# Two of four weight sums of a pair made by accumulating transfers instead of VectorE additions

**Profiler page.** One profiled execution on the slowest core, in us unless ns is written; L12 is line 12 of the kernel. 1 busy time (PEld: TensorE's weight loads), 2 busy tenths in 40 slices (PEclk: granted clock), 3 DMA queues, 4 the chain that ended last, 5 costly groups with the idle time before them and its releaser, 6 DMA issues.

```text
span 2342.8 us, 45364 instructions
## 1 busy us (share of the span) xinstructions
PE 2279.4 (97%) x18578; PEld 2180.6 (93%) x18578; DVE 1570.1 (67%) x2829; ACT 965.6 (41%) x2091; POOL 342.8 (15%) x388
## 2 busy tenths in 40 slices
PE   8999999999998999999999999999999999899999
PEld 6999999978887999999999999998788889899999
DVE  5588858666667756667575666757566678988643
ACT  4222232455566422223342222334555564455523
POOL 0000002321103400001220000123211146101000
PEclk9999999999999999999999999999999999999999
DMA  8355645422223145445524544551333331433332
GB/s 277 110 171 172 178 125 167 124 71 83 79 74 100 37 127 153 139 139 155 145 63 127 153 137 140 156 149 38 110 109 104 91 91 37 118 107 92 110 111 71
DMA packets 392797, 277.65 MB, mean 119 GB/s; under 512 B 11136, under 2 KB 349856, under 8 KB 392592
## 3 DMA queue, kind: packets, MB, share of 16 engines
q1 hardware_dynamic: 385792, 254.77, 37.7%
q0 software_dynamic: 6800, 19.99, 2.9%
HBM read 263.48 MB, written 12.81 MB: 118 GB/s over the span
## 4 chain that ended last, share of the span: by engine, by line
PE 85%; DVE 9%; issue 3%; ACT 2%; DMA 1%; SPq 0%; POOL 0%; DVEq 0%; ACTq 0%; POOLq 0%
PE lin L1231 55%; PE lin L1585 10%; PE lin L1427 6%; PE lin L1251 2%; PE ps_s L1639 2%; PE ps_o L1720 2%; DVE acc L2479 1%; PE ps_t L1661 1%; PE ps_s L1427 1%; DVE w_lo L2378 1%; DMA raw<-in_ffn_w_down 1%; PE ps_t L1608 1%; DVE h_lo L2596 1%; PE ps_s L1307 1%; DVE x L2570 1%
## 5 line engine op out<-in xcount | busy, mean ns | idle before, releaser
L2378 DVE TENSOR_TENSOR w_lo<-raw,w_hi 128x1024 fp32r<-128x1024 f32 (+1 forms) x272 | 334.3, 1232 | 206.3 <-ACT w_hi L1835 205.3
L1231 PE MATMUL lin<-h_hi,w_hi 128*128 128x272 f32 x2128 | 461.3, 290 | 8.1 <-DVE w_lo L2378 5.3
L1231 PE MATMUL lin<-h_hi,w_lo 128*128 128x272 f32 x2128 | 458.6, 289 | 0.0
L1231 PE MATMUL lin<-h_lo,w_hi 128*128 128x272 f32 x2128 | 456.8, 288 | 0.0
L1835 ACT ACTIVATE w_hi<-raw 128x1024 fp32r<-128x1024 f32 (+1 forms) x272 | 280.0, 1037 | 210.3 <-DMA raw<-in_ffn_w_down 161.4
L1231 PEld LDWEIGHTS lin<-h_hi,w_hi 128*128 128x128 f32 x2128 | 341.5, 189 | 11.2 <-issue 6.3
L1231 PEld LDWEIGHTS lin<-h_lo,w_hi 128*128 128x128 f32 x2128 | 341.8, 189 | 0.0
L1231 PEld LDWEIGHTS lin<-h_hi,w_lo 128*128 128x128 f32 x2128 | 339.7, 189 | 0.0
L2479 DVE SCALAR_TENSOR_TENSOR acc<-raw,silu_c,acc 128x512 f32<-128x512 f32 x448 | 314.3, 761 | 0.0
L1231 PE MATMUL lin<-act_hi,w_hi 128*128 128x272 f32 x1296 | 284.2, 289 | 5.5 <-DVE w_lo L2378 4.9
L1231 PE MATMUL lin<-act_hi,w_lo 128*128 128x272 f32 x1296 | 281.4, 288 | 0.0
(11 more groups left out here) (419 smaller groups left out, 4345.1 us busy)
## 6 DMA issues: line engine op xcount, KB each, us to landing
raw<-in_w_ada SPq DMA_DIRECT2D x128, 512.0 KB, 3.9
raw<-in_ffn_w_gate SPq DMA_DIRECT2D x88, 512.0 KB, 4.0
raw<-in_ffn_w_up SPq DMA_DIRECT2D x88, 512.0 KB, 3.9
raw<-in_ffn_w_down SPq DMA_DIRECT2D x64, 448.0 KB, 4.4
raw<-in_ffn_w_down SPq DMA_DIRECT2D x32, 512.0 KB, 5.2
raw<-in_w_in_ab SPq DMA_DIRECT2D x24, 512.0 KB, 3.8
raw<-in_w_in_c SPq DMA_DIRECT2D x24, 512.0 KB, 3.9
start_w<-in_w_ada SPq DMA_DIRECT2D x16, 512.0 KB, 11.7
```

What stands on the lines that cost most here:

```text
L1231: m = nc.tensor.matmul(out[a], w_tile(w, k), mv[:, k0 + k, half(a)], start=first and k == 0 and n == 0, stop=last and k == u["tiles"] - 1 ...
L2378: nc.vector.tensor_tensor(w_all(w_l, u["tiles"]), src, w_all(w_h, u["tiles"]).bitcast(F32), ALU.subtract).then_inc(lo_done, 1)
```

**Timings so far.**

| what | value |
|---|---|
| time, median of 2 runs | 2339.77 us (2337.69 to 2341.84) |
| profiled execution: its time, its span | 2344.81 us, 2342.8 us |
| TensorE busy | 2279.4 us, 97% of the span |
| VectorE busy | 1570.1 us, 67% |
| ScalarE busy | 965.6 us, 41% |
| Pool busy | 342.8 us, 15% |
| granted TensorE clock | 0.996 |
| transfers issued by SyncE | 254.77 MB, 37.7% of 16 DMA engines |
| transfers issued by Pool | 19.99 MB, 2.9% |

**Reference program.**

```python
def _swiglu(h, wg, wu, wd):
    return (jax.nn.silu(h @ wg) * (h @ wu)) @ wd

x = _sub_out(x, mod, 2, norm_post[li, 2],
             _swiglu(h, ffn_w_gate[li, 1], ffn_w_up[li, 1], ffn_w_down[li, 1]), MACARON_W)
```

**Change tried.** Pool issues two accumulating transfers for each pair. One adds g1, read from HBM, to u1 in `raw`, once the up block has landed; the other adds u1, read from HBM, to u2 in `raw`, once V's low part is done. A transfer waits for the transfer of the same kind of the pair before. VectorE keeps two of the four additions, which now read g and u2 only, and makes them after the low part of A instead of before it. ScalarE starts the high part of A once both transfers have landed, and that of B once both additions are done.

```diff
--- before.py
+++ after.py
@@ -598,6 +598,8 @@
         t_hi_done = sem("t_hi_done")
         t_lo_done = sem("t_lo_done")
         w_summed = sem("w_summed")
+        s1_landed = sem("s1_landed")
+        s3_landed = sem("s3_landed")
         part_copied = sem("part_copied")
         gate_summed = sem("gate_summed")
         late_silu = sem("late_silu")
@@ -1162,10 +1164,24 @@
                 add(t_f[4][:], t_f[2][:], part(h_hi, second, 0), ALU.subtract)
                 add(t_f[4][:], t_f[4][:], part(h_lo, second, 0), ALU.subtract)
 
+            def landed_sums(j, f):
+
+                u = U["u", j, f]
+                u1, u2 = raw[:, u["slot"], 0:4, :], raw[:, u["slot"], 4:8, :]
+                pool.wait_ge(raw_in[u["slot"]], u["landed"])
+                pool.wait_ge(s3_landed, 16 * pair_number(j, f))
+                nc.gpsimd.dma_start(u1, gate_d[j][f][:, 0:4, :], accum_op=ALU.add).then_inc(s3_landed, 16)
+                pool.wait_ge(lo_done, U["V", j, f]["idx"] + 1)
+                pool.wait_ge(s1_landed, 16 * pair_number(j, f))
+                nc.gpsimd.dma_start(u2, up_d[j][f][:, 0:4, :], accum_op=ALU.add).then_inc(s1_landed, 16)
+
             def up_sums(j):
 
+                landed_sums(j, SEVEN[j][0])
                 for f in SEVEN[j]:
                     n = pair_number(j, f)
+                    if f + 1 < FT:
+                        landed_sums(j, f + 1)
                     pool.wait_ge(part_copied, 4 * n + 4)
                     nc.gpsimd.tensor_tensor(kept(3), kept(3), kept(2), ALU.add).then_inc(up_summed, 1)
 
@@ -1829,7 +1845,12 @@
                 if u["behind"] is not None:
                     act.wait_ge(unit_done, ws.count[u["behind"]])
                 if name[0] in "AB":
-                    act.wait_ge(w_summed, 4 * pair_number(*name[1:]) + (2 if name[0] == "A" else 4))
+                    n = pair_number(*name[1:])
+                    if name[0] == "A":
+                        act.wait_ge(s1_landed, 16 * n + 16)
+                        act.wait_ge(s3_landed, 16 * n + 16)
+                    else:
+                        act.wait_ge(w_summed, 2 * n + 2)
                 dst = slot_hi[u["hl"]]
                 src = raw[:, u["slot"], 4:8, :] if name[0] == "V" else raw_all(u, dst)
                 nc.scalar.activation(w_all(dst, u["tiles"]), src, ACT.Copy).then_inc(hi_done, 1)
@@ -2381,15 +2402,12 @@
             def weight_sums(j, f):
 
                 g, u = (raw[:, U[x, j, f]["slot"], :, :] for x in "gu")
-                g1, g2, u1, u2 = g[:, 0:4, :], g[:, 4:8, :], u[:, 0:4, :], u[:, 4:8, :]
-                done = 4 * pair_number(j, f)
-                dve.wait_ge(lo_done, U["V", j, f]["idx"] + 1)
-                nc.vector.tensor_tensor(u2, u1, u2, ALU.add).then_inc(w_summed, 1)
-                dve.wait_ge(w_summed, done + 1)
-                nc.vector.tensor_tensor(u1, g1, u1, ALU.add).then_inc(w_summed, 1)
-                dve.wait_ge(w_summed, done + 2)
+                g1, g2, u2 = g[:, 0:4, :], g[:, 4:8, :], u[:, 4:8, :]
+                n = pair_number(j, f)
+                dve.wait_ge(lo_done, U["g", j, f]["idx"] + 1)
+                dve.wait_ge(s1_landed, 16 * n + 16)
                 nc.vector.tensor_tensor(g1, u2, g1, ALU.add).then_inc(w_summed, 1)
-                dve.wait_ge(w_summed, done + 3)
+                dve.wait_ge(w_summed, 2 * n + 1)
                 nc.vector.tensor_tensor(g2, g1, g2, ALU.add).then_inc(w_summed, 1)
 
             def block_lows(j, ks):
@@ -2414,7 +2432,6 @@
                 if not last:
                     split(("g", j, f + 1))
                     split(("V", j, f + 1))
-                    weight_sums(j, f + 1)
                 else:
                     split(("d", j, 0, 0))
                 dve.wait_ge(unit_done, ws.count[("P3", j, f), 1])
@@ -2425,6 +2442,7 @@
                         late_low(j, q)
                 else:
                     split(("A", j, f + 1))
+                    weight_sums(j, f + 1)
                 dve.wait_ge(unit_done, ws.count[("P2", j, f), 1])
                 nc.vector.tensor_tensor(kept(0), kept(0), w_bank, ALU.add).then_inc(gate_summed, 1)
                 dve.wait_ge(late_silu, n + 1)
@@ -2799,8 +2817,8 @@
                         block_lows(j, T_ORDER[2:4])
                         split(("g", j, f + 1))
                         split(("V", j, f + 1))
+                        split(("A", j, f + 1))
                         weight_sums(j, f + 1)
-                        split(("A", j, f + 1))
                     else:
                         split(("g", j, f + 1) if f + 1 < FT else ("d", j, 0, 0))
                     p = piece_at(jobs, 2 * f + 1)
```

**Estimate beforehand.** TensorE's 10.5 us per pair bounded the stage before; the change makes a loop through the second transfer, 13.8 us, the limit. 3.3 us more in 16 pairs give 53 us: 2340 + 53 = 2393 us, range 2358 to 2440.

**Effect.** New time over old: 1.026, so slower.

The changed kernel takes 2401.09 us, median of 2 runs (2400.41 to 2401.77), against 2339.77 us before: 1.026 of the time, with a 95% interval of 1.0243 to 1.0277, or 61.3 us more.

The account below looks back on a forecast made before the run.

Parts of the forecast that it names:

- The main cause: Second accumulating transfer, between V's low part and A's split, closes a 13.8 us loop per pair; 16 pairs cost 53 us.
- The gain counted as nothing: Stage of the seven products: two VectorE additions of 0.69 us fewer per pair, 22 us in all, bring nothing.
- The transfer's length: Second accumulating transfer, 256 KB issued by Pool: estimated at 5.3 us, from 4.0 us for a plain one.
- the rest of the loop: A's and B's splits, two sums, product, next gate's low part, V's low part: 8.3 us, about 8.5 with hand-overs.
- The strongest way to the other side: Transfer no slower than plain, more overlap: loop 4.0 + 8.0 = 12.0 us, 24 us in all, 2364 us; within 2%: chance 0.42.

**Why the prediction of 2393 us, slower, was right.**

In short, for what follows: V is the second half (u2) of a pair's up block, A and B are the two pairs of sums that the scheme multiplies, and each is split into a high part by ScalarE and a low part by VectorE. VectorE's last work on a pair is its product, the gate's activation times the up values. The forecast said that the second transfer closes a loop of 13.8 us per pair, 5.3 for the transfer and 8.5 for the rest, against 10.5 us for TensorE's work, and that 16 pairs cost 53 us by it.

**The main cause, as forecast.** The cost is the place of the second accumulating transfer. It may start only when V's low part has been read out of the up block, A can't be split before it lands, and B's sums, B, the product, the next gate's low part and the next V follow on engines with a fixed order, so all of it forms one loop per pair. In the trace a turn takes 14.08 us, 5.33 us of them from V's low part through the landing to the start of A; TensorE needs only 10.5 us for a pair. With both transfers issued as soon as the up block has landed, and V split from the gate block so that this is possible, the kernel took 2351.5 us, not 2401.1: 50 of the 61 us hang on that place. With the same order and no transfers it took 2349.7 us, so outside the loop the transfers cost about 2 us. Two shorter transfers in the same place shortened the pair by what they brought A forward: 0.55 us earlier gave 0.54 us, 0.72 us gave 0.71. TensorE's clock, granted at 0.95 in the stage, isn't a part of the cost that could be seen: from A to the product it took 6.55 to 6.58 us at either clock.

**The gain counted as nothing, rightly.** The forecast took the 22 us of additions removed from VectorE as worthless, because TensorE was idle for about 2 us in the whole stage before. No run became faster than the kernel before: with the transfers issued early, and so two additions fewer on VectorE and no transfer in the loop, it took 2351.5 us.

**The transfer's length, right in part by luck.** It was estimated at 5.3 us, from 4.0 us for a plain transfer of 256 KB plus something for accumulating and for the loads beside it. Issue to landing measured 4.8 us in the median (4.4 to 5.5), 0.5 less. But 0.42 us until Pool issued and 0.16 us until ScalarE went on come to it, where the forecast allowed 0.2 us for all hand-overs of the loop; so the 5.33 us from V to A equal the estimate because one miss made up for the other. The 4.0 us was a choice as well: the trace before also has Pool's transfers of 256 KB at 2.7 us, from SBUF to HBM, which the forecast didn't weigh:

```profile
out<-k_nat POOLq DMA_DIRECT2D x16, 256.0 KB, 2.7
```

A plain transfer in its place landed after 4.1 us and gave 2393.1 us; half the bytes landed after 3.9 us and gave 2389.0 us. The size of the transfer was thus a minor lever: halving it returned 12 of 61 us. The Trainium skill, page "DMA: Bandwidth & Descriptors", section "Anatomy of one DMA — SWDGE (gpsimd) path", fits such a transfer with about 2.0 us plus the bytes at 436 GB/s. That would be 2.6 us for 256 KB, an estimate from that page; the plain transfer here, beside 1 MB of loads for each pair, took 4.1 us, and the measurement decides. The 2.7 us above agree with the page.

**The term that was too small: the rest of the loop, put at 8.5 us.** It measured 8.75 us in the chain, without the 0.58 us of hand-overs around the transfer, and the one term that was missed is VectorE's first sum behind A, counted as 0.69 us. It takes 1.26 us in 15 of 16 pairs, because the change moved it to the moment at which Pool adds the two parts of the up product. With Pool's addition cut from 272 to 16 columns the sum took 0.71 us, and the kernel 2394.7 us, 6.4 us less. The other terms came out 0.3 us below the count, because VectorE's low parts overlap with what follows them, and hid half of this miss. The loop was 14.1 us instead of 13.8, and that difference over the pairs, 4 to 5 us, with a first pair of 15.4 us, is most of the 8 us between 2393 and 2401.

**What the forecast didn't see: the order has a cost of its own.** Putting the sums for B behind A closes a second loop: product, ScalarE's copy of a partial product (P1), 24 matmuls on TensorE (P6 and P3, which free the buffer for A), A's high and low part, two sums, B's high and low part, product. With the stretched sum it is 10.91 us long, 0.4 us over TensorE's need. With the order changed and all four sums on VectorE the kernel took 2349.7 us, 9.2 us more than before; with Pool's addition small as well it took 2341.2 us against 2340.2 for the kernel before. In the changed kernel this loop is hidden behind the longer one, so it adds nothing to the 61 us, but it is why taking the transfer out of the loop didn't bring back all of it.

**The strongest way to the other side** was a loop of 12.0 us, from a transfer no slower than a plain one and more overlap. Neither came: even with a plain transfer in the place of the accumulating one the kernel took 2393.1 us, 2.2% over the kernel before.

**What stays open.** Landings of the same transfer vary by a microsecond and more within a run, and every such delay is paid in full; no run shows what makes one late. With Pool's addition cut to 16 columns the changed kernel gained 6.4 us, where 15 sums 0.57 us shorter would give 8.6; the rest wasn't traced.

**What to carry to other kernels.**

Before work is moved from an engine with idle time to a transfer, follow what must wait for the transfer and what the transfer must wait for: if both lie in one item of a pipeline with in-order engines, its full latency is paid for each item, 5.3 us here against 1.4 us for the additions it replaced. Bytes and busy shares say little about it; the sum of one turn of the loop, compared with the time of the limiting engine per item (10.5 us), gave the result within 8 us. A transfer whose operands are ready early costs little: with 32 of them of 256 KB outside the loop the kernel took 2351.5 us, and 2349.7 us with VectorE additions in their place. It still needs slack for the slowest landing, which was 9.8 us there and made one pair 5 us longer.

**What the runs showed of the hardware that was not expected.**

- A VectorE addition with both inputs in SBUF that starts while Pool runs an addition in SBUF is held up by it, and Pool's addition seems to be held up in turn by the VectorE operation before it. In the kernel with the early transfers, Pool's addition and VectorE's low part of A and sums were (start us, duration us):

```profile
2087.62 1.02 POOL L1185 TENSOR_TENSOR work<-work 128x272 f32<-128x272 f32 x1 [7.33 <-ACT work L1971]
```

```profile
2086.79 1.23 DVE L2400 TENSOR_TENSOR w_lo<-raw,w_hi 128x1024 fp32r<-128x1024 f32 x1 [0.70 <-ACT w_hi L1856]
2087.94 1.26 DVE L2410 TENSOR_TENSOR raw<-raw 128x512 f32<-128x512 f32 x1
2089.23 0.69 DVE L2412 TENSOR_TENSOR raw<-raw 128x512 f32<-128x512 f32 x1
```

  The first sum ends at 2089.20, 0.56 us after Pool's end at 2088.64; the second, alone, takes 0.69 us. Pool's addition ends 0.62 us after the low part (2088.02). In the kernel before, the changed one, the one with early transfers and the one with the order alone it ends 0.61 to 0.64 us after the low part in every pair but the last, whether it is recorded as 1.02 or as 1.20 us long; with 16 columns it ends 0.06 to 0.09 us after it. So it seems to wait for the low part first, and the sum then for it. The Trainium skill, page "SBUF — State Buffer", section "SBUF: two separate sides", says that the port pair which VectorE and GpSimd share is an "exclusive lock", not shared bandwidth: whichever starts first holds it for its whole instruction, and VectorE operations with two SBUF inputs take part against a GpSimd operation that reads SBUF. The trace agrees: 1.26 us beside Pool's work, 0.69 us without it, 0.71 us with Pool's addition cut short. Only the last 0.13 us of the wait aren't seen: the sum ends 0.56 us after Pool's recorded end, where alone it takes 0.69.
- Adding in the transfer cost Pool 1.28 us to issue, against 0.77 us for the plain transfer of the same 256 KB and 1.19 us for adding 128 KB. The 0.51 us between the first two is about what the plain transfer gained from issue to A's start, 5.01 to 4.50 us in the mean of 14 pairs.
- TensorE's granted clock fell after some of its new idle times. In the changed kernel TensorE idled for 3.95 us up to 2041.97, and in the 4 us behind it (columns as above) the clock was 0.59 of the full 2.4 GHz, that is mostly its lower level of 1.2 GHz:

```profile
2038.00:2042.00 4.00, 0.05 (x2) 0.06 (x1) 0.75 (x1) 1.66 (x3) 0.09 (x1) 0.98 0.46 56
2042.00:2046.00 4.00, 4.00 (x20) 4.00 (x21) 3.46 (x6) 1.50 (x3) 2.34 (x2) 0.59 0.19 24
2046.00:2050.00 4.00, 4.00 (x34) 4.00 (x33) 2.90 (x4) 2.42 (x5) 0.80 (x1) 1.00 0.80 179
```

  20 matmuls ran in those 4 us and 34 in the next 4. Over the stage the clock was 0.95, where it was 1.00 in the kernel before. Not every idle time was followed by a fall: TensorE idled for 2.5 us up to 2084.22, and the clock was 1.00 from 2075 to 2103. The slower clock cost nothing that could be seen: the chain from A to the product took as long in turns at 0.88 as in turns at 1.00.
